# Last stage of a decoder step: gated expert sum on TensorE, every tile with buffers of its own

### What does this kernel compute?

```python
# x: the trunk after attention; gates: its two gates; y0, y1: the outputs of its two experts
h = x + gates[0] * y0 + gates[1] * y1                      # end of hier_moe and its residual add
y = h * lax.rsqrt(jnp.mean(h * h, -1, keepdims=True) + 1e-6) * norm_final
# beside it: the last 8 rows of each window of sw_k and sw_v are the sample's new keys and values
```

### What was edited?

`combine` is written anew. Every tile has buffers of its own, and all loads are issued at once without a wait: the `y` parts of a tile as one transfer on SyncE's queue, the `x` tiles on ScalarE's. VectorE multiplies the identity by each column of gates, which gives 18 diagonal matrices; TensorE adds `x`, `gate0*y0` and `gate1*y1` in PSUM with three matmuls for each half of a tile's columns (128x512, float32). ScalarE squares from PSUM, VectorE scales from PSUM into the buffer of `x`, and SyncE stores from there, its stores being issued behind its loads. The loop is unrolled. The buffers of the two stages ahead are closed before `combine`.

The diff, with the removed lines left out (they are in the listing above):

```diff
@@ -2236,111 +2236,90 @@
         def sem(name):
             return phase_semaphore(nc, t["phase_sems"], f"com_{name}")
 
...
+        g_final, eps = sb("g_final", [P, D_MODEL]), sb("eps", [P, 1])
+        x, y = [sb(f"x{i}", [P, D_MODEL]) for i in range(TILES)], [sb(f"y{i}", [P, TOP_K, D_MODEL]) for i in range(TILES)]
+        squares, stat = sb("squares", [P, D_MODEL]), sb("stat", [P, 3 * TILES])
+        gate_on = sb("gate_on", [P, TILES * TOP_K, P])
+        BANKS, HALVES = 4, (slice(0, 512), slice(512, D_MODEL))
+        bank = [ctx.enter_context(nc.psum_tensor(f"com_bank{n}", [P, D_MODEL], F32)) for n in range(BANKS)]
+        gain_in, x_in, y_in = sem("gain_in"), [sem(f"x_in{i}") for i in range(TILES)], [sem(f"y_in{i}") for i in range(TILES)]
+        eps_set, spread, summed, squared, rooted, inverted = sem("eps_set"), sem("spread"), sem("summed"), sem("squared"), sem("rooted"), sem("inverted")
+        normed, tails_in, stored = [sem(f"normed{i}") for i in range(TILES)], sem("tails_in"), sem("stored")
 
         def rows_of(i):
...
+            return min(P, N_TOKENS - i * P)
 
         with nc.Block() as block:
             @block.sync
             def _(sp):
...
+                rows = t["expert_rows"][0:TOP_K * ROWS, :].rearrange("(c a p) d -> a p c d", c=TOP_K, p=P)
+                for i in range(TILES):
+                    n = rows_of(i)
+                    sp.dma_start(y[i][0:n, :, :], rows[i][0:n, :, :]).then_inc(y_in[i], 16)
                 new = slice(WINDOW - DEC_SEQ, WINDOW)
                 for out_name, rows in (("sw_k_new", "swk_all"), ("sw_v_new", "swv_all")):
                     sp.dma_start(t[out_name][:, new, :], t[rows][SEQ:N_TOKENS, :].rearrange("(b t) f -> b t f", t=DEC_SEQ)).then_inc(tails_in, 16)
...
+                for i in range(TILES):
                     n = rows_of(i)
...
+                    sp.wait_ge(normed[i], 1)
+                    sp.dma_start(t["y_all"][i * P:i * P + n, :], x[i][0:n, :]).then_inc(stored, 16)
                 sp.wait_ge(tails_in, 32)
+                sp.wait_ge(stored, 16 * TILES)
                 sp.wait_ge(t["shifted"], 16 * DEC_BATCH * 2 * SHIFT_PARTS)
 
             @block.vector
             def _(dve):
                 v_ = nc.vector
                 v_.memset(eps[:, :], EPS).then_inc(eps_set, 1)
+
+                for i in range(TILES):
+                    for c in range(TOP_K):
+                        last = v_.tensor_scalar(gate_on[:, 2 * i + c, :], ident[:, :], t["gates"][:, 2 * i + c:2 * i + c + 1], None, ALU.mult)
+                    last.then_inc(spread, 1)
+
+                def norm(i):
+                    n, s = rows_of(i), 3 * i
+                    dve.wait_ge(rooted, i + 1)
+                    v_.reciprocal(stat[0:n, s + 2:s + 3], stat[0:n, s + 1:s + 2]).then_inc(inverted, 1)
+                    dve.wait_ge(inverted, i + 1)
+                    v_.scalar_tensor_tensor(x[i][0:n, :], bank[i % BANKS][0:n, :], stat[0:n, s + 2:s + 3], g_final[0:n, :], ALU.mult, ALU.mult).then_inc(normed[i], 1)
+
                 dve.wait_ge(gain_in, 16)
...
+                for i in range(TILES):
+                    norm(i)
+
+            @block.tensor
+            def _(pe):
+                mm = nc.tensor.matmul
+                for i in range(TILES):
+                    n, out = rows_of(i), bank[i % BANKS]
+                    pe.wait_ge(spread, i + 1)
+                    pe.wait_ge(x_in[i], 16)
+                    if i >= BANKS:
+                        pe.wait_ge(normed[i - BANKS], 1)
+                    for at in HALVES:
+                        mm(out[0:n, at], ident[0:n, 0:n], x[i][0:n, at], start=True, stop=False)
+                        if at is HALVES[0]:
+                            pe.wait_ge(y_in[i], 16)
+                        mm(out[0:n, at], gate_on[0:n, 2 * i, 0:n], y[i][0:n, 0, at], start=False, stop=False)
+                        last = mm(out[0:n, at], gate_on[0:n, 2 * i + 1, 0:n], y[i][0:n, 1, at], start=False, stop=True)
+                    last.then_inc(summed, 1)
 
             @block.scalar
             def _(act):
+                act.dma_start(x[0][:, :], t["x_mid"][0:P, :]).then_inc(x_in[0], 16)
+                act.dma_start(g_final[:, :], row_broadcast(t["norm_final"])).then_inc(gain_in, 16)
+                for i in range(1, TILES):
+                    n = rows_of(i)
+                    act.dma_start(x[i][0:n, :], t["x_mid"][i * P:i * P + n, :]).then_inc(x_in[i], 16)
                 act.wait_ge(eps_set, 1)
 
...
+                for i in range(TILES):
+                    n, s = rows_of(i), 3 * i
+                    act.wait_ge(summed, i + 1)
+                    nc.scalar.activation(squares[0:n, :], bank[i % BANKS][0:n, :], ACT.Square, accum_out=stat[0:n, s:s + 1]).then_inc(squared, 1)
+                    act.wait_ge(squared, i + 1)
+                    nc.scalar.activation(stat[0:n, s + 1:s + 2], stat[0:n, s:s + 1], ACT.Sqrt, scale=1.0 / D_MODEL, bias=eps[0:n, 0:1]).then_inc(rooted, 1)
 
 
 OUTPUTS = {
@@ -2444,9 +2423,10 @@
         for phase in phases:
 
             if phase is attend_window:
...
+                late_ctx = ctx.enter_context(ExitStack())
+                t["mix"] = MixWeights(nc, late_ctx)
             if phase is mix_and_route:
...
+                t["expert"] = ExpertStrips(nc, late_ctx)
             if phase is project:
                 latent_ctx = ctx.enter_context(ExitStack())
                 prompt_ctx = ctx.enter_context(ExitStack())
@@ -2457,6 +2437,8 @@
                 prompt_ctx.close()
             if phase is attend_latent:
                 latent_ctx.close()
+            if phase is experts:
+                late_ctx.close()
 
             nc.clear_and_free_semaphores(t["phase_sems"])
             nc.all_engine_barrier()
```

More of the change, by code:

```diff
@@ L2237, in sem @@
             return phase_semaphore(nc, t["phase_sems"], f"com_{name}")
[L2239 to L2254, removed]
-        def rows_of(i):
[L2257 to L2266, removed]
+        g_final, eps = sb("g_final", [P, D_MODEL]), sb("eps", [P, 1])
[7 more added lines that the diff above has]
+        normed, tails_in, stored = [sem(f"normed{i}") for i in range(TILES)], sem("tails_in"), sem("stored")
+        def rows_of(i):
+            return min(P, N_TOKENS - i * P)
         with nc.Block() as block:
@@ L2270, in _ @@
             def _(sp):
-                sp.dma_start(g_final[:, :], row_broadcast(t["norm_final"])).then_inc(gain_in, 16)
+                rows = t["expert_rows"][0:TOP_K * ROWS, :].rearrange("(c a p) d -> a p c d", c=TOP_K, p=P)
+                for i in range(TILES):
+                    n = rows_of(i)
+                    sp.dma_start(y[i][0:n, :, :], rows[i][0:n, :, :]).then_inc(y_in[i], 16)
                 new = slice(WINDOW - DEC_SEQ, WINDOW)
@@ L2274, in _ @@
                     sp.dma_start(t[out_name][:, new, :], t[rows][SEQ:N_TOKENS, :].rearrange("(b t) f -> b t f", t=DEC_SEQ)).then_inc(tails_in, 16)
-                def step(i, u, r):
+                for i in range(TILES):
                     n = rows_of(i)
[L2278 to L2283, removed]
+                    sp.wait_ge(normed[i], 1)
+                    sp.dma_start(t["y_all"][i * P:i * P + n, :], x[i][0:n, :]).then_inc(stored, 16)
                 sp.wait_ge(tails_in, 32)
+                sp.wait_ge(stored, 16 * TILES)
                 sp.wait_ge(t["shifted"], 16 * DEC_BATCH * 2 * SHIFT_PARTS)
@@ L2290, in _ @@
                 v_.memset(eps[:, :], EPS).then_inc(eps_set, 1)
-                dve.wait_ge(gain_in, 16)
[L2293 to L2314, removed]
@@ L2316, in _ @@
-                by_pairs(dve, step)
-                norm(TILES - 1, 0, PAIRS)
+                for i in range(TILES):
[8 more added lines that the diff above has]
+                    v_.scalar_tensor_tensor(x[i][0:n, :], bank[i % BANKS][0:n, :], stat[0:n, s + 2:s + 3], g_final[0:n, :], ALU.mult, ALU.mult).then_inc(normed[i], 1)
@@ L2319, in _ @@
             @block.scalar
             def _(act):
-                act.wait_ge(eps_set, 1)
[L2323 to L2341, removed]
@@ L2342, in _ @@
-                act.wait_ge(stored[0], 16 * (PAIRS + 1))
-                act.wait_ge(stored[1], 16 * PAIRS)
+                act.dma_start(x[0][:, :], t["x_mid"][0:P, :]).then_inc(x_in[0], 16)
[3 more added lines that the diff above has]
+                    act.dma_start(x[i][0:n, :], t["x_mid"][i * P:i * P + n, :]).then_inc(x_in[i], 16)
+                act.wait_ge(eps_set, 1)
@@ L2446, in program @@
             if phase is attend_window:
-                t["mix"] = MixWeights(nc, ctx)
+                late_ctx = ctx.enter_context(ExitStack())
+                t["mix"] = MixWeights(nc, late_ctx)
             if phase is mix_and_route:
-                t["expert"] = ExpertStrips(nc, ctx)
+                t["expert"] = ExpertStrips(nc, late_ctx)
             if phase is project:
```

### What does the profiler show before the change?

The page is one execution under the profiler, slowest core; times in us unless marked ns, Lnnn a source line. Parts: engine busy times, 40 slices in busy tenths (PEclk is TensorE's granted clock), DMA queues, the critical chain, the costliest instruction groups (busy, mean ns, idle before and its releaser), DMA issues. The chain is left out here.

```text
span 1920.2 us, 28826 instructions
## 1 busy us (share of the span) xinstructions
PE 1563.5 (81%) x11257; PEld 770.7 (40%) x11257; DVE 563.4 (29%) x1698; ACT 419.5 (22%) x893; POOL 227.8 (12%) x280
## 2 busy tenths in 40 slices
PE   6699999699988788787455899659999999989730
PEld 3345444355544365555233455433333333322210
DVE  0222222266666412323222355520011001000016
ACT  1112112155555412222011243200010010000012
POOL 0000100000000076763000000010010011010000
PEclk9799999899999969999677899769999999999875
DMA  9599999712322099996699223198999999999638
GB/s 337 194 303 293 304 312 293 171 28 66 110 88 72 23 340 334 356 339 225 244 413 388 94 97 121 55 406 348 408 401 419 412 405 407 413 406 424 250 128 271
DMA packets 136677, 513.61 MB, mean 267 GB/s; under 512 B 24808, under 2 KB 65448, under 8 KB 106152
## 3 DMA queue, kind: packets, MB, share of 16 engines
q1 hardware_dynamic: 110664, 340.88, 47.2%
q0 software_dynamic: 23520, 166.48, 24.4%
q10 hardware_dynamic: 2384, 4.72, 0.7%
HBM read 462.91 MB, written 116.23 MB: 302 GB/s over the span
## 5 line engine op out<-in xcount | busy, mean ns | idle before, releaser
L411 PE MATMUL a_bank<-a_w_in,a_x_t 128*128 128x512 f32 (+1 forms) x576 | 232.2, 564 | 8.0 <-DVE a_x_t L343 5.9
L852 POOL DMA_INDIRECT lat_turned_pages<-cache_blocks,lat_block_index x128 | 121.3, 947 | 404.5 <-DVE lat_row_index L1014 365.8
L2023 PE MATMUL ex_up_bank<-ex_matrix,ex_x_t 128*32 128x512 f32 x1376 | 158.7, 605 | 9.6 <-DMA ex_matrix<-w_up 9.6
L411 PEld LDWEIGHTS a_bank<-a_w_in,a_x_t 128*128 128x128 f32 x576 | 109.6, 192 | 125.4 <-issue 100.0
L2023 PE MATMUL ex_gate_bank<-ex_matrix,ex_x_t 128*32 128x512 f32 x1376 | 153.5, 595 | 0.0
L1541 PE MATMUL mix_bank<-mix_w_out,mix_o_t 128*128 128x512 f32 x288 | 128.3, 604 | 1.8 <-DVE mix_o_t L1718 1.0
L655 ACT ACTIVATE b_scores<-b_scores,b_low 128x256 f32<-128x256 f32 (+7 forms) x128 | 99.1, 775 | 121.1 <-DVE b_low L706 120.5
L913 PE MATMUL lat_sum_bank<-lat_rows,lat_probs_t 128*64 128x128 f32 x1024 | 69.5, 285 | 37.2 <-DVE lat_probs_t L1041 34.3
L607 PE MATMUL b_turn<-ident,b_scores 128*128 128x128 f32 x576 | 86.5, 280 | 15.6 <-ACT b_probs_t L664 10.9
L2048 PE MATMUL ex_gate_bank<-ex_matrix,ex_hidden_t 128*32 128x512 f32 x688 | 92.1, 595 | 2.2 <-DVE ex_hidden_t L2187 0.8
L2023 PEld LDWEIGHTS ex_up_bank<-ex_matrix,ex_x_t 128*32 128x32 f32 x1376 | 44.8, 112 | 117.4 <-issue 102.9
(11 more groups left out here) (367 smaller groups left out, 1848.6 us busy)
## 6 DMA issues: line engine op xcount, KB each, us to landing
ex_matrix<-w_gate SPq DMA_DIRECT2D x62, 1024.0 KB, 13.5
ex_matrix<-w_up SPq DMA_DIRECT2D x62, 1024.0 KB, 15.9
ex_matrix<-w_down SPq DMA_DIRECT2D x62, 1024.0 KB, 15.1
sw_v_new<-state_sw_v POOLq DMA_DIRECT2D x32, 1020.0 KB, 15.2
sw_k_new<-state_sw_k POOLq DMA_DIRECT2D x32, 1020.0 KB, 17.9
win_k_t<-window_k_t SPq DMA_DIRECT2D x8, 2560.0 KB, 16.1
win_v<-window_v SPq DMA_DIRECT2D x8, 2560.0 KB
com_y<-expert_rows SPq DMA_DIRECT2D x16, 512.0 KB, 7.3
```

Source lines behind the costliest of these rows:

```text
L411: last = mm(proj[n][:, 0:width], x_t[:, k, :], w_in[:, k, c0:c0 + width], start=(k == 0), stop=(k == KC - 1))
L852: gp.indirect_dma_start(out=turned_pages[s][b][:, d, :, :].rearrange("p a n -> p (a n)"), out_offset=None, in_=t["cache_blocks"], in_offse ...
L2023: last = mm(banks[p][strip(j), :], x_t[p][:, k, strip(j)], chunk(m, j, k, 0), start=(k == 0), stop=(k == KC - 1))
```

### How long did it take before?

| | |
|---|---|
| median of 3 runs | 1918.81 us (1916.45 to 1929.32) |
| profiled execution's own time | 1922.03 us, its span 1920.2 us |
| granted clock of TensorE, mean | 0.917 |
| first instruction of `combine` | 1852.31 us |
| busy, whole span | PE 81%, DVE 29%, ACT 22%, POOL 12% |

### Did it help?

About level: a run takes 0.43% less time than it did.

| | before | after |
|---|---|---|
| median | 1921.4 us (1916.45 to 1929.32, 9 runs) | 1913.86 us (1910.44 to 1915.89, 9 runs) |
| ratio, 95% interval | | 0.9957 (0.9942 to 0.9973) |
| profiled execution: its time, its span | 1922.03, 1920.2 us | 1910.44, 1908.6 us |
| first instruction of `combine` | 1852.31 us | 1846.89 us |
| `combine` to the end of the span | 67.9 us | 61.7 us |

The kernel is 0.43% faster, 8.3 us of 1921.4 (5.2 to 11.1 by the interval). The forecast was 1905 us, a gain of about 15. In the two profiled executions the spans differ by 11.6 us, but only 6.2 of that lies in `combine`; it began 5.4 us earlier in the profile after, behind stages that the change doesn't touch. So stages are compared here from the first instruction of `combine` to the end of the span.

A forecast was written before the change was run, and what follows sets the result against it. The forecast took `combine` as bound by bytes: loads from about 1855 take 35 us to 1890, stores 13 to 1903, landing and closing 2 to 1905; 1904 for the measured median, plus 1 for code fetch: 1905 us, range 1898 to 1914.

The forecast's parts named there:

- the term for TensorE: In the new `combine`, six matmuls a tile at 0.44 us each take 2.6 us, under the 3.75 us of a tile's arrival.
- What bounds the old stage: Old `combine` is bound by bytes: loads wait for free buffers, yet DMA engines run at a share of 0.99 and 1.00.
- The bytes: New `combine` moves 18.6 MB: loads take 35 us to 1890, stores 13 us to 1903, landing and closing 2 us.
- VectorE's sum: In old `combine`, the removed VectorE operations lay in the shadow of transfers, save the final few.
- The way to the other side: In `combine`, TensorE at half clock, 5.2 us a tile, 8 us tail loss: 1925 us; slower by over 1% 0.03.

### Why was the prediction right in its direction, and where its sum failed?

The forecast was 1905 us with a range of 1898 to 1914. The measured 1913.86 us lies just inside the end of that range, and that is luck: the term for TensorE in the sum was half of what it cost. Counted from the start of the last stage, the forecast was 52.7 us (1852.3 to 1905) and the profile has 61.7, 9.0 more. With the new loads kept and the gated sum put back on VectorE the stage took 54.4 us, so 7.3 of these 9.0 us come from the matmuls.

**What bounds the old stage: right.** The forecast read it as held by transfers that started only when a pair of buffers came free, with the DMA engines nearly full all the same. With all loads issued at once, and the sum left on VectorE, the kernel ran in 1905.36 us against 1919.28, a ratio of 0.993 (0.990 to 0.996), and the last stage took 54.4 us instead of 67.9. The whole gain of the change lies in this part: loads issued ahead into buffers of their own, together with the moved stores, the unrolled loop and the closed buffers, which no run separates.

**The bytes: right to 1.7 us.** The forecast had 18.6 MB moved by 1903 and the end at 1905, 52.7 us after the stage's start. With loads and stores like that and no matmuls the stage took 54.4 us. In the changed kernel windows of 5 us between 1855 and 1870 had 409 to 423 GB/s where the old mix of loads and stores had 335 and 353; from 1870 to 1890 they had 324 to 400. The Trainium skill, in "DMA: Bandwidth & Descriptors", section "Bandwidth", lists 425 GB/s for a 16 MB read from device memory on one core; the windows of 409 to 423 GB/s agree with that.

**TensorE: wrong, and this is the step that failed.** The forecast took a float32 matmul of 128x512 at full clock as 0.44 us, from a row that showed 16 of them in 7.03 us, and so six a tile as 2.6 us, under the 3.75 us in which a tile arrives: "TensorE need not bind". The 16 were records, and the code has 8 matmuls there: one for each 128 of the 1,024 features. One matmul is two records and costs 0.86 us, six are 5.15 us, and that is longer than a tile takes to arrive. (A tile's three parts are 1.57 MB, so its arrival at 400 GB/s is 3.9 us, not 3.75; this changes nothing.) With that, TensorE bound the changed stage from 1854.5 to 1901.6, 47.1 us without a gap: 53 matmuls at 0.86 us are 45.6, and the first ones, at a granted clock of 0.50, add nearly all the rest. The Trainium skill has the same price in another form: "FP8 and Floating Point Precision", section "TensorE Precision Notes", counts four passes for a true float32 matmul. By that, 4 x 512 columns at 2.4 GHz would be an estimate of 0.85 us; the trace's 0.86 us agrees.

**The main cause of the measured outcome.** The change is two changes of opposite sign. The loads without waits win 13.5 us in the stage (67.9 to 54.4); the matmul sum alone, with the old loads, loses 6.4 (67.9 to 74.3). Together they are 61.7 us, 6.2 less than before, close to the sum of the two, 7.1. Most of what is missing of the forecast 15 us is TensorE's: from six matmuls a tile to eight the stage grew from 61.7 to 76.9 us, 0.84 us for each matmul, and with four it fell to 54.9 us, level with the 54.4 us of the sum on VectorE. It fell by no more because TensorE then waited for loads three times (4.3 us) and more of its matmuls ran at less than full clock (some 5 us lost, against 1.5).

**VectorE's sum: wrong too.** The forecast said that its two operations had lain in the shadow of transfers. In the kernel before they stand in every round of the chain of waits, between the landing of one load and the issue of the next:

```profile
1870.75 8.11 DMA com_y<-expert_rows
1879.20 1.30 DVE com_one L2298
1880.52 1.30 DVE com_both L2301
1882.04 0.33 SPq L2279
```

The chain has five such pairs, 13 of its 68 us. Moving the sum gave nothing because its new place is slower: with the old order of loads, five matmuls stand there and take 4.6 us, where the two operations took 2.6. What a round without either would have gained, with the DMA engines nearly full, no run shows. The forecast also didn't compare the two places of the sum under the new loads: VectorE does a whole tile, scaling included, in 4.03 us, TensorE needs 5.15 us for the sum alone.

**The way to the other side.** The forecast feared 5.2 us a tile if TensorE stayed at half clock. That figure came true at full clock. From the forecast's own start, 1852.3, the measured stage would end at 1914.0 and not at the 1925 named. The matmuls began their unbroken run 7.6 us after the stage's start where the forecast had 12.7, which is 5 us of the difference, and from the last matmul to the end were 7.0 us where it had 13: most stores were done during the matmuls, and the DMA share was at 0.65 and 0.26 in the last ten microseconds of matmuls. The clock cost the changed kernel little: 0.50 when TensorE had been idle, 0.81 in the next five microseconds and 1.00 from then to the last tile.

### What carries over to other kernels?

Before pricing an operation by a row of the profile, count it in the code: here a float32 matmul appears as two records, and the time of one record is half its price. When a change both frees the loads and moves the arithmetic to another engine, work out the time of a tile on each engine under the new loads; the slower of arrival and arithmetic is the stage, and here the engine that was to be relieved (4.03 us a tile) was faster than the one that took over (5.15 us). A large change that moves the time little is worth splitting: one half of this one was worth more alone. Before calling an operation free because transfers take most of the time, look whether the next transfer waits for it.

### What did the runs show of the hardware that was not expected?

- A matmul with 64 rows and 64 weight columns took as long as one with 128, 0.86 us, in the last tile; neither its rows nor its weight columns counted.
- Early tiles arrive later than the mean rate says. With `x` on one queue and `y` on another, both ran at once: in the kernel with the sum on VectorE, from 1856 to 1872, 3.35 MB came on one and 3.16 MB on the other, though a tile needs twice as much `y` as `x`. So `x` tiles that nobody needed yet took a share of the rate. The first sums began there at 1857.63, 1862.01, 1866.95 and 1871.90, 4.4 to 5.0 us apart, where 1.57 MB at 400 GB/s are 3.9 us. In the changed kernel TensorE's 5.15 us a tile hide this.
- The granted clock fell in the middle of the stage. With four matmuls a tile TensorE waited 0.81, 1.29 and 2.16 us for loads between 1870 and 1882.25; the clock had been 1.00 from 1870 to 1880, and then was 0.80 and 0.86 in two windows of 5 us.
- The stages ahead scatter by about as much as the change is worth. In the six profiled executions `combine` began between 1846.89 and 1853.75, 6.9 us apart, though their code before it is the same but for the place where the buffers of two stages are opened.
